# Six of eleven w_down pairs loaded as f32 straight into SBUF, and the sample's pooling columns projected last

## The edit

The w_down blocks 2 to 5 and 8 to 13 (pairs 1, 2, 4, 5, 6) are still copied to dn_d ahead of time, in two DMAs where there were four. The other six pairs (0, 3, 7, 8, 9, 10) are loaded by GpSimd from the f32 weight straight to wdn, with the cast on the way: 0, 7 and 8 after the load of the last state group, 3, 9 and 10 after the last state group is used up and stored. The sample's pooling columns (u) and the values (v) move to the end of its input projection, and what waited for v as the last now waits for u. The buffers s_GS, s_osq and s_mixT move to 20,480 bytes past the region's start, behind xk, so that ScalarE no longer waits for a store from xk before it writes s_GS, and the residual rows of (3, 3) are loaded earlier in SyncE's order.

```diff
--- before.py
+++ after.py
@@ -196,6 +196,7 @@
         s_kAT = Q("s_kAT", [128, 4, 128], BF16); s_qAT = Q("s_qAT", [128, 4, 128], BF16); s_kAk = Q("s_kAk", [128, 512], BF16); s_vtk = Q("s_vtk", [128, 512], BF16)
         s_PT = Q("s_PT", [128, 4, 128], BF16); s_eAe = Q("s_eAe", [128, 4, 16])
         S0b = [Q("S0b%d" % i, [128, 4, 128], BF16) for i in range(2)]; s_kA2 = Q("s_kA2", [128, 4, 128], BF16); vblk = [Q("vblk%d" % i, [128, 4, 128], BF16) for i in range(2)]
+        Q.at = max(Q.at, 77632 + 20480)
         s_GS = Q("s_GS", [128, 4, 128]); s_osq = Q("s_osq", [128, 512], BF16); s_mixT = Q("s_mixT", [128, 8, 128], BF16)
         s_R, s_t1 = s_K1, s_E2
         Q = Region(nc, 77632 + 36864, 122688)
@@ -381,18 +382,19 @@
 
         def pe_in_sample():
             pe.wait_ge(hT_set('n1', 4, 0))
-            for group, j0, n in (('q', 2, 4), ('f', 6, 4), ('g', 14, 4), ('u', 0, 2), ('qx', 18, 2)):
-                p = mix_banks.take(pe, ('in', 4, group), in_set(4, group))
+            for group, j0, n in (('q', 2, 4), ('f', 6, 4), ('g', 14, 4), ('qx', 18, 2), ('v', 10, 4), ('u', 0, 2)):
+                p = mix_banks.take(pe, ('in', 4, group), vtk_set(4, 0) if group == 'v' else in_set(4, group))
+                if group == 'v':
+                    for kk in range(8):
+                        ins = pe.e.matmul(p[:, :], lhsT=hTs[:, kk, :], rhs=win[:, kk, 1280:1792], start=(kk == 0), stop=(kk == 7))
+                    ins.then_inc(v_mm.tick(4, 0), 1)
+                    continue
                 for j in range(j0, j0 + n):
                     for kk in range(8):
                         ins = pe.e.matmul(p[:, (j - j0) * 128:(j - j0 + 1) * 128], lhsT=win[:, kk, j * 128:(j + 1) * 128], rhs=hTs[:, kk, :], start=(kk == 0), stop=(kk == 7))
                 ins.then_inc(in_mm.tick(4, group), 1)
                 if group == 'q':
                     pe_onorm(3, 3)
-            p = mix_banks.take(pe, ('v', 4, 0), vtk_set(4, 0))
-            for kk in range(8):
-                ins = pe.e.matmul(p[:, :], lhsT=hTs[:, kk, :], rhs=win[:, kk, 1280:1792], start=(kk == 0), stop=(kk == 7))
-            ins.then_inc(v_mm.tick(4, 0), 1)
             for c in range(2):
                 pe_pool(3, c, mix_banks)
 
@@ -982,17 +984,17 @@
             act.e.activation(out=s_QS[:], in_=head('q'), func=AF.Silu).then_inc(in_set.tick(4, 'q'), 1)
             act.wait_ge(in_mm(4, 'f'))
             act.e.activation(out=s_TH[:], in_=head('f'), func=AF.Tanh, scale=0.5).then_inc(in_set.tick(4, 'f'), 1)
-            act.wait_ge(in_mm(4, 'g')); act.wait_ge(x1_out[3](2, 3))
+            act.wait_ge(in_mm(4, 'g'))
             act.e.activation(out=s_GS[:], in_=head('g'), func=AF.Silu).then_inc(in_set.tick(4, 'g'), 1)
-            act.wait_ge(in_mm(4, 'u')); act.wait_ge(pool_dve(3, 1, 'd')); act.wait_ge(pp_T(1))
-            act.e.activation(out=xp[:, :, :, 15:23], in_=banks.of('in', 4, 'u')[:, 0:256].rearrange("p (c b t) -> p c b t", c=2, b=16), func=AF.Copy).then_inc(in_set.tick(4, 'u'), 1)
             act.wait_ge(in_mm(4, 'qx'))
             act.e.activation(out=s_qxT[:], in_=banks.of('in', 4, 'qx')[:, 0:256].rearrange("p (c t) -> p c t", c=2), func=AF.Copy).then_inc(in_set.tick(4, 'qx'), 1)
             act.wait_ge(v_mm(4, 0))
-            act.e.activation(out=s_vtk[:], in_=banks.of('v', 4, 0)[:, :], func=AF.Copy).then_inc(vtk_set.tick(4, 0), 1)
+            act.e.activation(out=s_vtk[:], in_=banks.of('in', 4, 'v')[:, :], func=AF.Copy).then_inc(vtk_set.tick(4, 0), 1)
             act.wait_ge(in_set(4, 'f'))
             for h in range(4):
                 act.e.activation(out=s_E2[:, h, :], in_=s_TH[:, h, :], func=AF.Ln, scale=lbc[:, 4 + h:5 + h], bias=lbc[:, h:h + 1]).then_inc(lnf_set.tick(4, h), 1)
+            act.wait_ge(in_mm(4, 'u')); act.wait_ge(pool_dve(3, 1, 'd')); act.wait_ge(pp_T(1))
+            act.e.activation(out=xp[:, :, :, 15:23], in_=banks.of('in', 4, 'u')[:, 0:256].rearrange("p (c b t) -> p c b t", c=2, b=16), func=AF.Copy).then_inc(in_set.tick(4, 'u'), 1)
 
         def act_decay_sample():
             act.wait_ge(scan_set(4, 3))
@@ -1141,7 +1143,7 @@
             if of == 'n1' and 0 < t < 4:
                 dve.wait_ge(in_mm(t - 1, 19))
             elif of == 'n2':
-                dve.wait_ge(in_mm(3, 19) if t == 0 else v_mm(4, 0) if t == 4 else b_mm(t - 1, 21))
+                dve.wait_ge(in_mm(3, 19) if t == 0 else in_mm(4, 'u') if t == 4 else b_mm(t - 1, 21))
             dve.e.tensor_tensor(out=out, in0=pb.rearrange("p (k n) -> p k n", k=8),
                                 in1=prm[:, gcol:gcol + 8].unsqueeze(2).to_broadcast([128, 8, 128]), op=ALU.mult).then_inc(hT_set.tick(of, t, s), 1)
 
@@ -1542,7 +1544,7 @@
             dve_onorm(3, 3)
             dve_pool_out(3, 0)
             dve_pool_out(3, 1)
-            dve.wait_ge(v_mm(4, 0))
+            dve.wait_ge(in_mm(4, 'f'))
             dve_gate_sample()
             for s in range(4):
                 dve_out(3, s, 0)
@@ -1597,7 +1599,7 @@
             elif n == 12:
                 pool.e.dma_start(out=v_d[:, :, :, :], in_=cv.rearrange("b (m p) f -> p b m f", p=128)).then_inc(c_kv.tick('v'), 16)
             else:
-                a, b = 6 * (n - 13), min(22, 6 * (n - 12))
+                a, b = ((2, 6), (8, 14))[n - 13]
                 pool.e.dma_start(out=dn_d[:, a:b, :], in_=w_dn.rearrange("(k p) n -> p k n", p=128)[:, a:b, :]).then_inc(c_dn.tick(n), 16)
 
         def pool_keys(g):
@@ -1632,6 +1634,10 @@
             h, b4, S = i // 4, (i % 4) * 4, S0f[i % 4][:]
             pool.wait_ge(decay_set(4, 3)); pool.wait_ge(s0b_set(i))
             pool.e.tensor_tensor(out=S, in0=S, in1=s_eAe[:, h, b4:b4 + 4].unsqueeze(2).to_broadcast([128, 4, 128]), op=ALU.mult).then_inc(s0b_set.tick(i, 'e'), 1)
+
+        def pool_dn(i):
+
+            pool.e.dma_start(out=wdn[:, 2 * i:2 * i + 2, :], in_=w_dn.rearrange("(k p) n -> p k n", p=128)[:, 2 * i:2 * i + 2, :]).then_inc(d_dn[dn_batch[i]].tick(i), 16)
 
         def pool_program():
             pool.e.memset(wbd[:], 0.0).then_inc(wbd_zero.tick(0), 1)
@@ -1651,7 +1657,7 @@
                 for s in range(4):
                     pool.wait_ge(hb_set('n1', t, s))
                     k = 4 * t + s
-                    for n in range(17 * k // 12, 17 * (k + 1) // 12):
+                    for n in range(15 * k // 12, 15 * (k + 1) // 12):
                         pool_cast(n)
             for i in range(4):
                 pool_s0(i)
@@ -1668,6 +1674,12 @@
                     pool_keys(k + 4)
                 if k < 12:
                     pool_s0(k + 4)
+                if k == 11:
+                    pool.wait_ge(decay_set(4, 3))
+                    pool_dn(0)
+                    pool.wait_ge(hb_set('n2', 0, 3)); pool.wait_ge(x1_out[0](3, 3)); pool.wait_ge(av_mm(5))
+                    pool_dn(7)
+                    pool_dn(8)
                 pool_s0b(k + 3)
                 if 3 <= k <= 5:
                     pool_values(2 * k - 6)
@@ -1675,6 +1687,12 @@
                 if k == 7:
                     pool_values(6)
                     pool_values(7)
+            pool.wait_ge(so_mm(15)); pool.wait_ge(s0b_set(15, 'e'))
+            pool_dn(3)
+            for i in range(12, 16):
+                pool.wait_ge(d_ohs[i % 4](i))
+            pool_dn(9)
+            pool_dn(10)
 
 
         rows_of = lambda d, t, s: d[t * 512 + s * 128:t * 512 + (s + 1) * 128, :]
@@ -1742,7 +1760,7 @@
             sp.e.dma_start(out=wup[:, r, :, :], in_=up_d[r, :, :, :]).then_inc(d_up[r].tick(0), 16)
 
         def sp_dn(i):
-            sp.wait_ge(c_dn(16))
+            sp.wait_ge(c_dn(14))
             sp.e.dma_start(out=wdn[:, 2 * i:2 * i + 2, :], in_=dn_d[:, 2 * i:2 * i + 2, :]).then_inc(d_dn[dn_batch[i]].tick(i), 16)
 
         def sp_conv_rows(t):
@@ -1779,20 +1797,21 @@
                 sp_x1(t - 1, 0)
                 sp_x1(t - 1, 1)
                 sp_x1(t - 1, 2)
+                if t == 3:
+                    sp_xr(3, 3)
                 if t < 3:
                     sp_xn(*ahead[t + 1][0])
                     sp_xn(*ahead[t + 1][1])
                 sp_x1(t - 1, 3)
             for s in range(3):
                 sp_xr(3, s)
-            sp_xr(3, 3)
             sp.wait_ge(pp_set(1))
             sp.e.dma_start(out=o_pool_p[:, :], in_=ppo[0:15, :]).then_inc(d_omkv.tick('pp'), 16)
             sp.wait_ge(pool_dve(3, 1, 'd'))
             sp.e.dma_start(out=sp_tok[:], in_=spool.rearrange("(h q) c -> q h c", q=120)).then_inc(d_sp.tick(0), 16)
             sp.wait_ge(sf_set(3, 3, 1))
             sp.e.dma_start(out=o_hgrn_p.rearrange("h d v -> d h v"), in_=Sf[:]).then_inc(d_ohp.tick(0), 16)
-            sp.wait_ge(v_mm(4, 0))
+            sp.wait_ge(in_mm(4, 'u'))
             for r in range(2):
                 sp_up(r)
             for s in range(4):
@@ -1811,13 +1830,6 @@
                 if i == 6:
                     sp.wait_ge(o_mm(3, 3)); sp.wait_ge(scan_set(3, 3))
```

(13 more changed lines are left out.)

## What the kernel has to compute

```python
def trunk_layer(x, mem_k, mem_v, pool_hist, pos0, S0, conv_hist, lb, ...):
    h = rmsnorm(x, ln1_g)
    proj = h @ w_in                                    # 1024 -> 2560
    u, q, fp, i, g, qx = jnp.split(proj, SPLITS, axis=-1)
    o_pool, new_pool = pool_mixer(u, pool_hist, pos0, pool_w, pool_scale)
    o_hgrn, new_S = hgrn2_mixer(q, fp, i, g, S0, lb, onorm_g)
    o_x = cross_attn(qx, mem_k, mem_v)
    x = x + jnp.concatenate([o_pool, o_hgrn, o_x], axis=-1) @ w_out
    f_out, new_conv = conv_ffn(x, conv_hist, ln2_g, w_up, conv_w, conv_b, w_down)
    x = x + f_out
    return x, new_pool, new_S, new_conv

def conv_ffn(x, hist, ln2_g, w_up, conv_w, conv_b, w_down):
    ab = rmsnorm(x, ln2_g) @ w_up                      # 1024 -> 2 x 2816
    a, b = ab[..., :D_FF], ab[..., D_FF:]
    ...                                                # causal conv of width 3 on a
    out = (jax.nn.gelu(conv) * b) @ w_down             # 2816 -> 1024
```

## Where the time went without the edit

| | |
|---|---|
| time, median of 3 | 954.54 us (953.91 to 959.82) |
| profiled execution | 960.43 us, span 959.4 us on core 0 |
| spans of the cores | 926.0 to 959.4 us |
| busy share of the span | PE 84%, DVE 55%, ACT 47%, POOL 9% |
| software queue | 38.31 MB, 31.4% of the 16 engines' span |
| hardware queue | 78.43 MB, 27.2% |
| TensorE idle before the output projections (L488), ended by ScalarE's copy L988 of the sample's pooling columns | 7.9 us |
| chain that ended last | PE 69%, DMA 9%, ACT 6%, another core or an unknown queue 5%, DVE 5%, issue 5% |

### Its profile

One profiled execution on the slowest core, in us unless ns is written; L12 is line 12 of the kernel. 1 busy time (PEld: TensorE's weight loads), 2 busy tenths in 40 slices (PEclk: granted clock), 3 DMA queues, 4 the chain that ended last, 5 costly groups with the idle time before them and its releaser, 6 DMA issues.

```text
span 959.4 us, 14394 instructions; the slowest of 8 cores (926.0 to 959.4 us)
## 1 busy us (share of the span) xinstructions
PE 805.2 (84%) x4728; PEld 403.3 (42%) x4812; DVE 526.1 (55%) x963; ACT 450.6 (47%) x740; POOL 84.3 (9%) x109
## 2 busy tenths in 40 slices
PE   2966699998999613388879999999999999998996
PEld 1433344444446301144433444444444444444652
DVE  3044766867778410176655256663566635665453
ACT  5178687687687200244335534651345514332351
POOL 3005020101001000145320000000000000000000
PEclk9978899999999866699999999999999999999998
DMA  8989999999999999558686450101401013000012
GB/s 161 179 152 149 162 173 144 202 147 170 190 145 158 165 147 249 194 161 242 149 253 222 128 174 24 44 1 44 165 11 45 1 66 110 1 1 2 2 67 103
DMA packets 74105, 117.66 MB, mean 123 GB/s; under 512 B 3927, under 2 KB 51686, under 8 KB 72592
## 3 DMA queue, kind: packets, MB, share of 16 engines
q0 software_dynamic: 45184, 38.31, 31.4%
q1 hardware_dynamic: 28848, 78.43, 27.2%
HBM read 123.19 MB, written 44.95 MB: 175 GB/s over the span
## 4 chain that ended last, share of the span: by engine, by line
PE 69%; DMA 9%; ACT 6%; another core or an unknown queue 5%; DVE 5%; issue 5%; POOL 0%; SPq 0%; DVEq 0%; ACTq 0%; POOLq 0%
PE ps L726 16%; PE ps L689 15%; PE ps L693 13%; PE ps L331 9%; PE ps L488 5%; DMA sb_win<-w_in 2%; PE ps L360 2%; PE ps L706 2%; DMA sb_S0f<-shgrn 2%; DMA x_d<-sb_xk 1%; DMA sb_xr<-mem 1%; PE ps L325 1%; DVE sb_hT L1145 1%; DMA sb_x<-x_tok 1%
## 5 line engine op out<-in xcount | busy, mean ns | idle before, releaser
L689 PE MATMUL ps<-sb_hT,sb_wup 128*128 128x512 bf16 x683 | 171.0, 392 | 33.2 <-DMA sb_wup<-up_d 29.5
L1050 ACT ACTIVATE sb_cbuf<-ps,sb_prm 128x512 f32<-128x512 f32 x88 | 68.3, 776 | 226.7 <-PE ps L689 126.1
L693 PE MATMUL ps<-sb_hT,sb_wup 128*128 128x512 bf16 x691 | 167.2, 383 | 0.7
L726 PE MATMUL ps<-sb_wdn,sb_mT 128*128 128x512 bf16 x685 | 152.0, 379 | 1.8 <-DMA sb_wdn<-dn_d 0.7
L331 PE MATMUL ps<-sb_hT,sb_win 128*128 128x512 bf16 x497 | 114.3, 385 | 8.7 <-DVE sb_hT L1145 4.5
L689 PEld LDWEIGHTS ps<-sb_hT,sb_wup 128*128 128x128 bf16 x704 | 69.4, 100 | 115.8 <-issue 40.7
L693 PEld LDWEIGHTS ps<-sb_hT,sb_wup 128*128 128x128 bf16 x704 | 69.5, 99 | 86.3 <-issue 5.9
L726 PEld LDWEIGHTS ps<-sb_wdn,sb_mT 128*128 128x128 bf16 x704 | 68.3, 98 | 80.3 <-issue 1.6
L331 PEld LDWEIGHTS ps<-sb_hT,sb_win 128*128 128x128 bf16 x512 | 50.4, 99 | 69.7 <-issue 12.0
L1465 DVE SCALAR_TENSOR_TENSOR sb_cbuf<-ps,sb_prm,sb_cbuf 128x510 f32<-128x510 f32 x88 | 65.8, 748 | 9.2
L1510 DVE TENSOR_TENSOR sb_xd<-ps,sb_xd 128x512 f32<-128x512 f32 x34 | 23.5, 691 | 85.2 <-PE ps L726 85.2
(11 more groups left out here) (245 smaller groups left out, 988.6 us busy)
## 6 DMA issues: line engine op xcount, KB each, us to landing
up_d<-w_up POOLq DMA_DIRECT2D x22, 512.0 KB, 76.3
sb_wup<-up_d SPq DMA_DIRECT2D x11, 1024.0 KB, 44.9
sb_xd<-x_d SPq DMA_DIRECT2D x17, 512.0 KB, 3.8
y_tok<-sb_xd SPq DMA_DIRECT2D x17, 512.0 KB, 2.8
sb_xn<-x_tok SPq DMA_DIRECT2D x15, 512.0 KB, 12.1
sb_xr<-x_tok SPq DMA_DIRECT2D x14, 512.0 KB, 15.2
x_d<-sb_xr SPq DMA_DIRECT2D x13, 512.0 KB, 11.0
sb_xm<-x_d SPq DMA_DIRECT2D x12, 512.0 KB, 4.3
```

Source lines behind the costliest of these rows:

```text
L689: ins = pe.e.matmul(pa[:, :], lhsT=wup[:, r, kk, o:o + 128], rhs=hT[:, kk, :], start=(kk == 0), stop=(kk == 7))
L693: ins = pe.e.matmul(pb[:, :], lhsT=wup[:, r, kk, 256 + o:256 + o + 128], rhs=hT[:, kk, :], start=(kk == 0), stop=(kk == 7))
L726: ins = pe.e.matmul(p[:, :], lhsT=m, rhs=wdn[:, kk, c * 512:(c + 1) * 512], start=(kk == 0), stop=(kk == 21))
L1050: act.e.activation(out=cbuf[j % 3][:], in_=banks.of('a', t, j)[:, :], func=AF.Identity, scale=cw(2, j), bias=cb(j)).then_inc(c_id.tick(t, ...
```

## Expected

The prediction took TensorE to be bound by DMA where the change acts: 954.5 - 26 (front waits) - 2 (projection order) + 2 (new wait at the first down-projection), about 928.5 us, range 912 to 945.

## Timing with the edit

The kernel now needs 2.7% less time.

The changed kernel takes 929.85 us (median of 4 runs, 928.63 to 930.94) beside 954.22 us for the kernel before: ratio 0.9731, 95% interval 0.9693 to 0.9769. The profiled execution's slowest core is core 3 with a span of 928.5 us; the cores span 913.1 to 928.5 us, where before they spanned 926.0 to 959.4 us. Some executions show a lower granted clock on one die and take over 1,000 us, and the ratios leave them out.

A forecast was written before the change was run, and what follows sets the result against it.

The forecast's parts named there:

- main cause: Before the first up-projection: TensorE waits on full DMA engines; 3.15 MB fewer w_down copies shorten the waits, about -26 us.
- Order part: Before the output projections: pooling columns projected last remove a 7.9 us TensorE idle, mostly becoming longer wup wait; 2 us gain.
- the first wrong term: Ahead of the first up-projection: shorter wup and keys' waits and a little clock, -26 us, plus -2 us from projection order.
- the software queue runs dry 20 to 25 us earlier: Before the first up-projection: the queue finishes its casts 20 to 25 us earlier, so the keys' wait almost goes.
- The price behind that step: Software queue's cast copies: 53.8% of 560 us spent on 38.31 MB, 7.9 us per MB.
- 25 us of full-engine work: In the saturated stretch before the first up-projection: 3.15 MB of copies removed, at 7.9 us per MB, about 25 us.
- a few us: At the first up-projection: TensorE's 29.5 us wait for the first wup block shrinks by a few us.
- the second wrong term: At the first down-projection: TensorE newly waits for pairs 3, 9 and 10, loaded late as f32; 2 us allowed.
- the price of 4.4 us per pair: Direct f32 loads of w_down: a 512 KB pair costs about 4.4 us, scaled from w_out's 2,048 KB in 17.4 us.
- the engines have room there: Near the first down-projection: DMA engines are 0.66 busy, so the late pairs add only 2 us of wait.
- The slow side: f32 loads collide with other traffic, first down-projection 15 us late, front gives 3 us: 967 us; slower by over 1%: 0.05.

## Afterwards

### Why the time came out right, with two terms wrong

The time was forecast as about 928.5 us, 26 us less than before, and is 929.85 us, 24.4 us less. The direction and the main cause were right; that the number is so close is luck. The gain ahead of the first down-projection and the cost at it were both mis-sized, by about 8 to 10 and 13 us, and the two errors cancel.

**Main cause, right.** The copies of w_down from f32 to bf16 in HBM kept the DMA engines full until 387 us (core 0), and TensorE's waits for the first wup block and for the first keys hung on that queue. The change takes 12 of 22 blocks, 3.15 MB, out. With this part alone the kernel had the ratio 0.9741 to the one before; with the copies put back into the changed kernel the ratio was 1.0154, and the two waits were 28.4 and 26.6 us again. The two queues in the kernel before, core 0, 340 to 360 us (packets, MB, share of the 16 engines):

```profile
q0 software_dynamic: 820, 1.64, 74.3%
q1 hardware_dynamic: 819, 1.19, 28.6%
```

The w_up loads run in the second queue, the copies in the first. By the Trainium skill's page "DMA: Bandwidth & Descriptors", section "Queues, rings and completion order", an SDMA engine goes round-robin between the queues it has work for, a packet at a time. These two rows agree in the packets, 820 and 819, though not in the time: the copies' packets take 74.3% of the engines. So fewer copies help both waits: the wup load shares less, and the keys, which stand behind the copies in the same queue, come sooner.

**Order part, right in its mechanism, its 2 us not seen.** Projecting the pooling columns last was held to be worth 2 us, because the wup block and not TensorE sets when the up-projection starts. With the order part alone the 7.0 us idle before the output projections vanished, the sum of idle and the two waits went only from 49.2 to 47.5 us (medians), and the time was 0.45% longer (953.81 us, ratio 1.0045). With the loads part alone the ratio was 0.9741, with both 0.9731 and, on another chip, 0.9770: the order part brought no gain that can be measured.

**Size of the front gain, the first wrong term.** It was put at 26 + 2 us. The sum of idle and waits fell by 35.8 us, from 49.2 to 13.4 us, and the first down-projection starts 38.3 us earlier. The failing step is "the software queue runs dry 20 to 25 us earlier": its last copy of w_down landed 39 us earlier (377.2 and 338.2 us, medians). The price behind that step, 7.9 us of all 16 engines per copied MB, was right. From the landing of the copy ahead of w_down's to that of the last one, 305 to 387 us, the kernel before shows on core 0

```profile
q0 software_dynamic: 2873, 6.23, 61.1%
q1 hardware_dynamic: 2667, 9.29, 40.1%
```

which is 0.611 x 82 / 6.23 = 8.0 us per MB (7.9 to 8.6 over the cores). But 25 us of full-engine work was taken for 25 us of the queue's time, while the queue had only 0.61 of the engines here and up to 0.72 on another core: 25 us of work are 35 to 41 us of its time. This is an estimate, as no run changed the share alone, but it fits the 39 us measured. The forecast's "a few us" for wup was too little in the same way. With the loads part alone, where TensorE's idle of 7.0 us stays, the wup wait shrank by 22.4 us (26.6 to 4.2, medians). The keys' wait could only fall to nothing, and did. On one chip, with the order part in both kernels, taking the copies out and loading the six pairs plain (with other pairs' values, so that nothing is cast) took the time from 953.81 to 914.10 us, so 39.7 us is what the front is worth when nothing is paid behind it.

**Cost at the down-projection, the second wrong term.** It was put at 2 us and is 14.6 us, the growth of the time from the first down-projection to the end (437.8 to 452.4 us). Of these, 11.6 us are TensorE's wait, which grew from 0.5 to 12.1 us (medians). It waits 10.1 to 15.1 us there for the pairs 3, 9 and 10, which are issued last. Made plain bf16 loads in the same queue and order, these three took the wait from 13.4 to 3.0 us and the kernel from 920.15 to 911.03 us on one chip. The failing steps are two. The first is the price of 4.4 us per pair, a share of w_out's 17.4 us: the last pair landed after 16.7 us. The second is "the engines have room there", read from 530 to 540 us of the kernel before, where they were 0.66 busy. That window lies behind the loads: on that core the first down-projection starts at 520.3 us (and not at 527) and the last w_down load was issued by 514.3 us. In the changed kernel the engines are full from 450 us until the pairs have landed. So the last store of states, for which pairs 9 and 10 wait, landed after 16.0 us in place of 3.0 us (14.2 to 17.8 and 2.4 to 3.6 us over the cores). Before, these two pairs were issued by 501.3 us, 19 us ahead of the down-projection; now the last is issued at 473.7 us, 4 us ahead of the down-projection at 477.8 us. Windows of the kernel after, core 3:

```profile
450.00:460.00 10.00, 7.04 (x36) 2.96 (x35) 5.01 (x9) 3.08 (x5) 2.42 (x3) 1.00 1.03 223
460.00:470.00 10.00, 8.68 (x41) 3.68 (x39) 6.07 (x13) 6.48 (x8) 0.00 (x0) 1.00 1.05 204
...
477.00:482.00 5.00, 2.28 (x11) 0.84 (x9) 3.54 (x10) 3.57 (x7) 0.00 (x0) 1.00 1.03 231
482.00:490.00 8.00, 0.00 (x0) 0.00 (x0) 0.00 (x0) 1.59 (x3) 0.00 (x0) 0.65 1.00 269
490.00:500.00 10.00, 9.47 (x41) 4.15 (x42) 1.82 (x2) 3.00 (x6) 0.00 (x0) 0.77 0.47 163
```

The last row shows part of the other 3 us: after the wait the granted clock is 0.77 for 10 us, against 1.00 before it.

**The slow side did not come.** It was the collision of the f32 loads with the stores and the other loads, 15 us late at the down-projection, with only 3 us won at the front. Its first half did come, as 14.6 us inside the down-projection; the front won twelve times as much as it assumed.

### What to carry to other kernels

Work in a saturated queue is paid by whatever stands behind it, even if nobody waits for that work itself; find the wait that ends last and see which queue it stands in. Price the removed bytes in time of all engines, then divide by the share of the engines that this queue has in the stretch: here 25 us of work were 39 us of waiting. Moving bytes out of a saturated stretch is paid again where they land: look at when the last of them can be issued, how long before its reader that is, and how full the engines are in just those microseconds. Read that window ahead of the reader, and remember that the change itself fills it. A wait removed ahead of a queue-bound point (here 7 us of TensorE's idle) makes the next waits longer and need not shorten the time.

### What the runs showed of the hardware

One and the same weight has three prices on the DMA engines here, per MB of bf16 that arrives. The copy from f32 to bf16 within HBM took 8.0 us of all 16 engines (core 0 of the kernel before, 305 to 387 us). In single windows of 20 us there it took more or less: 9.1 us at 340 to 360 us, and 0.456 x 20 / 1.48 = 6.2 us at 360 to 380 us. In the kernel after, 440 to 540 us, core 3, the software queue held mainly the cast loads to SBUF, and the hardware queue plain loads and stores:

```profile
q1 hardware_dynamic: 5399, 14.63, 46.3%
q0 software_dynamic: 1794, 3.67, 21.1%
```

These are 21.1 / 3.67 = 5.7 us per MB with the cast and 46.3 / 14.63 = 3.2 us without. A copy and a later plain load thus cost about 8.0 + 3.2 = 11.2 us per MB against 5.7 us for the direct load. By these windows the direct load is the cheaper way as a sum, and loses only where it is issued too late. The prices are those of single stretches, with the other queue busy beside them.

The wait for the keys differed much between cores of the kernel before, from 0.0 us on core 2 (span 926.0 us) to 23.2 us on core 1 (957.4 us), and this made most of the spread of their spans: with each core's wait taken off its span, they lie between 926.0 and 937.3 us in place of 926.0 and 959.4 us.
